# S5 state matmuls behind the third head of the recurrent branch in every token group

## What was changed

In the second and third group the S5 state matmuls, the wait that guards their PSUM banks, their four weight blocks in the stream and the copies of their results (`states`) stand behind the third head instead of the second; the first group had them there already.

```diff
 def stream(c):
     for h in range(KD):
         early += [("xb", h), ("gb", h)]
-        if h == (2 if c == 0 else 1):
+        if h == 2:
             early += [("m1", b) for b in range(4)]
...
 def s5_states(c):            # TensorE
             pe.wait_ge(g.ut_in, 16 * STEP * (c + 1))
-            pe.wait_ge(g.gate_ok, 2 * (KD * c + (2 if c == 0 else 1)))
+            pe.wait_ge(g.gate_ok, 2 * (KD * c + 2))
...
 def front(c, start):         # TensorE
             for h in range(KD):
                 yield from lru_inputs(c, h)
...
-                if h == (2 if c == 0 else 1):
+                if h == 2:
                     yield from s5_states(c)
                     pe.wait_ge(g.v_ok, 4 * (c + 1))
...
 def front(c, start):         # VectorE
                 yield from recurrence(h)
-                if h == (1 if c == 0 else 0):
+                if h == 1:
                     yield from states()
```

## The program it belongs to

```python
xn = rms_norm(x, g_mix)
xa, xb, gb, ga_pre, gb_pre = split(xn @ w_in)
ya = s5_branch(xa, ...)        # bu = B u; h = scan(A, bu); y = C h + D u; gelu; glu
yb = rglru_branch(xb, gb, ...) # conv, gates, linear scan, for each of 8 heads
x = x + (sigmoid(ga_pre) * (ya @ w_a) + sigmoid(gb_pre) * (yb @ w_b)) @ w_out
q = rms_norm(x, g_ffn) @ w_q ; s = q . sub_keys ; top-16 of 128 twice, top-16 of the sums
x = x + sum_k softmax(top)_k * gelu(u_tab[idx_k] . xn) * v_tab[idx_k]
x = x + (p @ w_ple) * sigmoid(rms_norm(x, g_ple) @ w_ple_gate)
```

## The kernel as it stood

| what | value |
|---|---|
| median of 3 runs | 3765.84 us (3759.93 to 3766.31) |
| the profiled execution's own time | 3760.84 us |
| its span | 3759.0 us |
| TensorE (PE) busy | 2836.7 us, 75% |
| VectorE (DVE) busy | 2505.1 us, 67% |
| GpSimd (POOL) busy | 1448.8 us, 39% |
| ScalarE (ACT) busy | 1368.2 us, 36% |
| mean DMA rate | 353 GB/s |
| mean granted clock of TensorE | 0.867 |

### Its profile

The page is one execution under the profiler, slowest core; times in us unless marked ns, Lnnn a source line. Parts: engine busy times, 40 slices in busy tenths (PEclk is TensorE's granted clock), DMA queues, the critical chain, the costliest instruction groups (busy, mean ns, idle before and its releaser), DMA issues.

```text
span 3759.0 us, 36935 instructions
## 1 busy us (share of the span) xinstructions
PE 2836.7 (75%) x9988; PEld 1227.3 (33%) x9988; DVE 2505.1 (67%) x6218; ACT 1368.2 (36%) x3779; POOL 1448.8 (39%) x1493
## 2 busy tenths in 40 slices
PE   7899786876779889858677787878556776655565
PEld 5565432332334324413334343234212222211121
DVE  7710388668646668977688565589767556766774
ACT  2410123335334433233345444243234443433343
POOL 0500033347534333344374343343344234454442
PEclk9989998988789989978888899999778887877788
DMA  5433299998989999999989999999999789999995
GB/s 170 139 123 118 84 405 396 403 346 321 353 352 419 418 416 406 359 418 415 376 337 396 357 419 418 415 411 404 390 422 420 303 313 386 420 422 421 406 394 224
DMA packets 246572, 1326.57 MB, mean 353 GB/s; under 512 B 53136, under 2 KB 65936, under 8 KB 106320
## 3 DMA queue, kind: packets, MB, share of 16 engines
q0 software_dynamic: 156672, 1140.92, 75.0%
q1 hardware_dynamic: 89696, 183.30, 13.8%
HBM read 1305.87 MB, written 18.25 MB: 352 GB/s over the span
## 4 chain that ended last, share of the span: by engine, by line
DMA 34%; issue 17%; DVE 16%; PE 16%; ACT 4%; SPq 4%; POOL 3%; DVEq 0%; POOLq 0%; ACTq 0%
DMA ring<-in_uv,idxu 31%; PE psC L678 7%; DVE ring L1418 7%; PE psF L365 4%; SPq L1543 2%; SPq L1531 2%; PE psF L639 2%; PE psF L561 2%; POOL ring L1491 2%; DVE sih L1255 1%; DMA o_y<-xn 1%; DVE srep L1251 1%; DMA su<-xaT 1%; DVE sih L1260 1%; ACT dg L921 1%
## 5 line engine op out<-in xcount | busy, mean ns | idle before, releaser
L1491 POOL DMA_INDIRECT ring<-in_uv,idxu x1088 | 1266.4, 1164 | 2112.9 <-PE psC L678 1382.8
L678 PE MATMUL psC<-ring,dg 128*64 128x512 f32 x4352 | 1304.8, 726 | 730.8 <-ACT dg L921 729.4
L1418 DVE CUSTOM_DVE_ANT_0 ring<-ring,xn2c 128x1024 f32<-128x1024 f32 x1088 | 1318.5, 1227 | 731.9 <-DMA ring<-in_uv,idxu 722.8
L678 PEld LDWEIGHTS psC<-ring,dg 128*64 128x64 f32 x4352 | 337.6, 156 | 1549.6 <-issue 1547.5
L910 ACT ACTIVATE act<-dot 128x2 f32<-128x2 f32 x544 | 110.5, 203 | 1585.2 <-DVE dot L1418 1583.7
L365 PE MATMUL psF<-xnT,wr 128*128 128x384 f32 (+1 forms) x1728 | 569.3, 481 | 7.1 <-DVE V L1176 5.4
L365 PEld LDWEIGHTS psF<-xnT,wr 128*128 128x128 f32 x1728 | 325.0, 193 | 279.8 <-issue 98.5
L921 ACT ACTIVATE dg<-fold,coef 128x64 f32<-128x64 f32 x1088 | 321.2, 340 | 39.7 <-PE psC L678 37.9
L914 ACT ACTIVATE coef<-act,gw 128x1 f32<-128x1 f32 x1088 | 261.1, 287 | 18.0
L365 PE MATMUL psF<-xn2T,wr 128*128 128x384 f32 (+1 forms) x768 | 256.3, 479 | 1.2 <-ACT xn2T L830 1.2
L910 ACT ACT_TABLE_LOAD x145 | 186.0, 1283 | 30.7 <-DVE dot L1418 28.3
(11 more groups left out here) (250 smaller groups left out, 2432.0 us busy)
## 6 DMA issues: line engine op xcount, KB each, us to landing
wr<-in_w_wq SPq DMA_DIRECT2D x48, 512.0 KB, 7.9
ring<-in_uv,idxu POOLq DMA_INDIRECT x1088, 12.5
wr<-in_w_xb SPq DMA_DIRECT2D x24, 512.0 KB, 7.8
wr<-in_w_gb SPq DMA_DIRECT2D x24, 512.0 KB, 6.8
wr<-w_m SPq DMA_DIRECT2D x24, 512.0 KB, 5.6
wr<-in_w_ga SPq DMA_DIRECT2D x24, 512.0 KB, 7.8
wr<-in_w_gp SPq DMA_DIRECT2D x24, 512.0 KB, 7.7
wr<-in_w_yb SPq DMA_DIRECT2D x24, 512.0 KB, 7.7
```

Source lines behind the costliest of these rows:

```text
L678: ins = nc.tensor.matmul(psC[TS * half:TS * (half + 1), ab, :], dg[:, G % DIAGS, :], ring[:, G % RING, D + 512 * half:D + 512 * (half + 1) ...
L1418: ins = v.tensor_tensor_reduce(ring[:, G % RING, 0:D], ring[:, G % RING, 0:D], xn2c[:, side_of(G, o), :], 1.0, 0.0, ALU.mult, ALU.add, dot ...
L1491: pool.indirect_dma_start(out=ring[:, G % RING, :], out_offset=None, in_=a["uv"], in_offset=bass.IndirectOffsetOnAxis(ap=idxu[:, u % 2, k: ...
```

## On the chip

The kernel now needs 0.52% more time.

| | before | after |
|---|---|---|
| median | 3765.84 us | 3786.07 us (3778.25 to 3790.84, 5 runs) |
| ratio | | 1.0052, 95% interval 1.0036 to 1.0068 |
| profiled execution's own time | 3760.84 us | 3786.07 us |
| span | 3759.0 us | 3784.3 us |
| TensorE busy | 2836.7 us | 2831.6 us |

The kernel became slower by 20.2 us.

The account below looks back on a forecast made before the run. The prediction took the start of GpSimd's state chain to set the group's end. It added 10 us, 5 us of lost products in each of two groups, to 3766 us: 3776 us, range 3757 to 3796.

Parts of the forecast that it names:

- the wait for the weights: TensorE, second group: 20.72 us before the state matmuls; forecast to stay about 21 us, for the third head's first weights.
- the lost overlap: Third head's products, some 11 us of TensorE, run ahead of GpSimd's state chain: 5 us lost in each of two groups.
- The half: Share of the products' 11 us counted as lost, 5 us per group, as TensorE partly binds the chain's first part.
- time back: First part of GpSimd's chain, partly bound by TensorE, regains about half of the 11 us per group.
- a few us more: VectorE's state copies wait for the second recurrence, with no weight wait to hide it: a few us.
- The other side: Chain's start not setting the group's end, products filling one group's 20.72 us weight wait: about 3748 us; faster given 0.20.

## Afterwards

### Why the prediction had the direction right and half of the size

The change cost 20.2 us (a ratio of 1.0052), where 10 us were forecast. The loss has two causes of about the same size. The first is that TensorE stands waiting at the state matmuls' new place for VectorE's copies of their results and for ScalarE to read the second head's gates, waits that the wait for the weights had covered for the most part at the old place. With the copies split in two halves around VectorE's second recurrence, which took the waits for them away, 11.1 us came back; with the state matmuls put ahead of the gates, which took the gates' wait away and brought the copies' back to about their size of before, 10.7 us. The second is the lost overlap: the moved head's products no longer run beside GpSimd's state chain. 9.2 and 10.0 us stayed in these two kernels, and holding the chain back by 8 picks in the kernel before, so that more of the products run ahead of it with no matmul moved, cost 5.9 us.

- **The wait for the weights would stay, only for another block: right.** TensorE waited 18.5 and 19.9 us for the third head's weights, against 20.7 and 22.2 us for the state block before. The queue of the sync engine writes the S5 inputs out, waits for that, and issues eight transposed loads, which took 34.1 us in the second group, before anything behind them: the write was issued at 714.31 us, the first load at 729.46, the weights at 763.63. The Trainium skill, "DMA: Bandwidth & Descriptors", section "Anatomy of one DMA — SWDGE (gpsimd) path", says that a DMA's semaphore wait is served by the issuing sequencer before dispatch, and not by the DMA engines. It says so of GpSimd's path; the trace agrees for the sync engine's queue, which issued nothing in the 15 us between the write and the first load.
- **Products moved ahead of the chain would cost about half of their 11 us in each of two groups, 10 us in all: about right in size; how it is shared between the groups is open.** The half was a guess, so that 9.2 and 10.0 us stayed is in part luck. With the third group alone changed, and its state matmuls ahead of the gates, 8 us stayed (0.09 to 0.33%); in its trace 7.0 us of that fell where the products now stand, and the chain's stretch gave nothing back, as GpSimd and not TensorE set the pace there: before, GpSimd waited for TensorE in only 11.5 of 182 us beside the second group's chain and 7.8 of 126 us beside the third's. With both groups changed this way, one trace shows 6.9 us in the second group and 4.5 us in the third. In the changed kernel itself the second group's output matmuls came 8 picks later, and the burst at the group's end took up that delay: from pick 112 to 384 its two traces took 7 and 1 us less than before, so the "time back" that the prediction counted on is there, though within the scatter.
- **The copies would wait for the second recurrence, "a few us more": the step that failed, in its size.** The cause was named, but the sum gave it nothing: 3766 + 10 holds only the lost overlap. The waits for the copies rose from 13.6 to 29.6 us over the two groups, and the wait for the second head's gates, 6.8 and 1.9 us, wasn't thought of. Such a wait is not worth its length: for 29.6 us of waits gone in the one kernel and 22.4 us in the other some 11 us came back. At the old place the 20.7 us wait for the weights stood ahead of both, so the gates were read during it and the recurrence ran on; after the change the weights' wait comes earlier, ahead of the third head's products, and covers neither, and the copies stand behind a whole recurrence on VectorE. An estimate was to be had: the copies follow the recurrence on VectorE, which the program places 5 and 9 picks behind the gates, and TensorE reaches the state matmuls in the same pick as these gates.
- **The other side, that products fill the wait for the weights, would have given 3748 us: it didn't come**, since the products' own weights came behind the same loads. (3766 less the 20.72 us of one such wait is 3745; the prediction doesn't say how it came to 3748.)

What stays open: the exact split of the second half between the two groups, and between the products and the later chain. The kernel that held the chain back and the one that changed only the third group cost 5.9 and 8 us, and their intervals overlap; and no kernel had all the added waits taken away at once. Running the chain in fewer picks didn't bring the time back but cost another 8.7 us, for a reason that the runs don't show.

### What to carry to other kernels

A long wait on an engine that works in order hides every shorter wait that runs out during it; when work is moved out from under it, look up on the other engines when each of its inputs will be ready at the new place, and price each such wait. That price is an upper bound: here 22 and 30 us of waits taken away gave back some 11 us. Filling a wait with other work helps only if that work's own inputs don't come through the queue that is being waited for. And where another engine sets the pace, as GpSimd did beside its chain, work of a bottleneck engine is nearly free: moving it out of there can cost most of what it takes, here 8 us for some 10 us of products in the third group (an estimate: 32 records, 2.42 us for 8).

### What was not expected of the hardware

Beside the chain, once the products are done, TensorE's clock falls. From 820 to 912 us, with products in the gaps, the granted clock before was 0.93; from 918 to 972 us, with expert matmuls alone, 0.62, a mixture of the two levels. The same eight expert records take 1.94 us at the one level and 3.68 us at the other, here in the timeline of TensorE after:

```profile
946.22 1.94 PE L678 MATMUL psC<-ring,dg 128*64 128x512 f32 x8 [1.21 <-ACT dg L921]
953.32 3.68 PE L678 MATMUL psC<-ring,dg 128*64 128x512 f32 x8 [5.16 <-ACT dg L921]
```

The Trainium skill, "TensorE: Matmul & The Clock Gate", section "Part 1: The HAM clock gate", gives just two states, 1.2 and 2.4 GHz; the trace agrees, by 3.68 over 1.94, a factor of 1.9. The change lengthened the stretch without products from 59 to 72 us.
